# First feed-forward group unit by unit over both token tiles, first weight unit in four pieces

## The diff under test

The transfers are queued as: constants, x of tile 0, x of tile 1, then the first weight unit as four pieces of 256 KB, each with its own semaphore, then the other units. Each piece is split by itself. TensorE does the two tiles of each unit one after the other in the first group, takes the x transposes of both tiles before it, with six warm-up matmuls between them where eighteen followed the first tile's, and enters the loop with g = 1. ScalarE and VectorE have the first round of their loops written out: three units are split, then silu and the gating of both tiles, then the fourth unit.

```diff
@@ load_ffn, group
-                        if stage == "ffn0" and peeled and j == 3:
-                            load_x(1)
-                        load(n0 + j, src, None if peeled else g * 4 + (n0 + j - SLOTS + 1))
                         if stage == "ffn0" and peeled and j == 0:
                             sp.dma_start(squares, squares_in).then_inc(squares_landed, 16)
                             load_x(0)
+                            load_x(1)
+                            for k, landed in enumerate(piece_in + [raw_in[0]]):
+                                sp.dma_start(raw[:, 0, k * 512:(k + 1) * 512], w[k * P:(k + 1) * P, 0:512]).then_inc(
+                                    landed, 16)
+                            continue
+                        load(n0 + j, src, None if peeled else g * 4 + (n0 + j - SLOTS + 1))
@@ ScalarE, ffn_stage
-                with act.Fori(0, G_FULL - 1) as g:
+                if stage == "ffn0":
+                    split_units(n0 + 4, n0 + 7)
+                    filled(act, stage, 0, 0)
+                    silu(0, 512)
+                    filled(act, stage, 0, 1)
+                    silu(1, 512)
+                    split_units(n0 + 7, n0 + 8)
+                    for tok in range(TOKS):
+                        h_high(t0 + tok, (t0 + tok) % 2, 0, tok, 4)
+                with act.Fori(1 if stage == "ffn0" else 0, G_FULL - 1) as g:
@@ ScalarE, start
-            split_units(0, 1)
+            def split_piece(k):
+
+                part = slice(k * 512, (k + 1) * 512)
+                act.wait_ge(piece_in[k] if k < 3 else raw_in[0], 16)
+                act.activation(w_hi[:, 0, part], raw[:, 0, part], ACT.Copy).then_inc(piece_hi if k < 3 else hi_ready, 1)
+
             x_high("start", 0)
+            split_piece(0)
+            x_high("start", 1)
+            for k in range(1, 4):
+                split_piece(k)
             split_units(1, 4)
-            ffn_stage("ffn0", lambda: x_high("start", 1))
+            ffn_stage("ffn0", lambda: None)
@@ VectorE, ffn_stage
-                with dve.Fori(0, G_FULL - 1) as g:
+                if stage == "ffn0":
+                    split_units(n0 + 4, n0 + 7)
+                    gated(i0, 0, 512)
+                    gated(i0 + 1, 1, 512)
+                    split_units(n0 + 7, n0 + 8)
+                    for tok in range(TOKS):
+                        h_low(s0 + tok, (t0 + tok) % 2, 0, tok, 4)
+                with dve.Fori(1 if stage == "ffn0" else 0, G_FULL - 1) as g:
@@ VectorE, start (split_piece likewise, with piece_lo and lo_ready)
-            split_units(0, 1)
             x_low("start", 0)
+            split_piece(0)
+            x_low("start", 1)
+            for k in range(1, 4):
+                split_piece(k)
             split_units(1, 4)
@@ TensorE
+            def first_groups(n0, e0, turn_h):
...
+                pe.wait_ge(acc_free, e0)
+                copied("x", "start", 0, 0)
+                for j in range(4):
+                    for tok in range(TOKS):
+                        if j == 0 and tok == 0:
+                            ins = columns_unit(n0, 0, 0, {k: lambda k=k: piece_ready(k) for k in range(4)})
+                        else:
+                            if j < 2:
+                                copied("x", "start", tok, j)
+                            if j:
+                                pe.wait_ge(lo_ready, n0 + j + 1)
+                            ins = columns_unit(n0 + j, j, tok)
+                        if tok:
+                            ins.then_inc(unit_used, 1)
+                        elif j == 3:
+                            finish(0, ins)
+                group(0, e0 + 2, n0 + 4, range(4), columns_unit,
+                      {1: lambda: turn_h(0, 0, 4), 3: lambda: turn_h(0, 1, 4)})
@@ TensorE, ffn_stage
-                group(0, e0, n0, range(4), columns_unit, None, (*operand, 0), {3: {2: turn_rest}})
-                for part in range(2):
-                    copied(*operand, 1, part)
-                with pe.Fori(0, G_FULL - 1) as g:
+                if stage == "ffn0":
+                    first_groups(n0, e0, turn_h)
+                else:
+                    group(0, e0, n0, range(4), columns_unit, None, (*operand, 0), {3: {2: turn_rest}})
+                    for part in range(2):
+                        copied(*operand, 1, part)
+                with pe.Fori(1 if stage == "ffn0" else 0, G_FULL - 1) as g:
@@ TensorE, start
             warm_up(8)
             pe.wait_ge(x_landed[0], 16)
             turn_wide(("x", "start", 0), x[:, 0, :])
-            warm_up(18)
-
-            def turn_start():
-                pe.wait_ge(x_landed[1], 16)
-                turn_wide(("x", "start", 1), x[:, 1, :])
-
-            ffn_stage("ffn0", turn_start, ("x", "start"), True)
+            warm_up(6)
+            pe.wait_ge(x_landed[1], 16)
+            turn_wide(("x", "start", 1), x[:, 1, :])
+
+            ffn_stage("ffn0", lambda: None, ("x", "start"), True)
```

More of the change, by code:

```diff
@@ L319, in build_program @@
         raw_in = [sem(f"raw_in{i}") for i in range(SLOTS)]
+        piece_in = [sem(f"piece_in{i}") for i in range(3)]
+        piece_hi = sem("piece_hi")
+        piece_lo = sem("piece_lo")
         hi_ready = sem("hi_ready")
@@ L1003, in _, with split_piece @@
             dve.tensor_copy(diag_bf[:], squares[:, P:2 * P]).then_inc(masks_ready, 1)
-            split_units(0, 1)
+            def split_piece(k):
+                part = slice(k * 512, (k + 1) * 512)
+                if k < 3:
+                    dve.wait_ge(piece_hi, k + 1)
+                else:
+                    dve.wait_ge(hi_ready, 1)
+                dve.tensor_tensor(w_lo[:, 0, part], raw[:, 0, part], w_hi[:, 0, part].bitcast(F32),
+                                  ALU.subtract).then_inc(piece_lo if k < 3 else lo_ready, 1)
             x_low("start", 0)
+            split_piece(0)
+            x_low("start", 1)
+            for k in range(1, 4):
+                split_piece(k)
             split_units(1, 4)
-            ffn_stage("ffn0", lambda: x_low("start", 1))
+            ffn_stage("ffn0", lambda: None)
             n0 = UNIT_OF["nsa_in"]
@@ L1367, in group, with piece_ready @@
                 finish(tok, run_units(tok, n0, js, emit, between=between, inner=inner))
+            def first_groups(n0, e0, turn_h):
+                def piece_ready(k):
+                    if k < 3:
+                        pe.wait_ge(piece_lo, k + 1)
+                    else:
+                        pe.wait_ge(lo_ready, 1)
+                pe.wait_ge(acc_free, e0)
[4 more added lines that the diff above has]
+                            ins = columns_unit(n0, 0, 0, {k: lambda k=k: piece_ready(k) for k in range(4)})
+                        else:
+                            if j < 2:
[9 more added lines that the diff above has]
+                      {1: lambda: turn_h(0, 0, 4), 3: lambda: turn_h(0, 1, 4)})
             def ffn_stage(stage, turn_rest, operand, next_x):
```

## The computation

```python
def swiglu(x, w_gate, w_up, w_down):
    return (jax.nn.silu(x @ w_gate) * (x @ w_up)) @ w_down

x = post_norm(x, 0.5 * swiglu(x, ffn1_w_gate[layer], ffn1_w_up[layer], ffn1_w_down[layer]),
              ln_g[layer, 0], ln_b[layer, 0])
```

## Where the time went without the edit

| | |
|---|---|
| median of 3 runs | 1062.58 us (1061.91 to 1068.79) |
| the profiled execution's own time | 1059.66 us |
| its span | 1057.6 us |
| TensorE (PE) busy | 1024.9 us, 97% of the span |
| VectorE, ScalarE busy | 584.1 us, 477.0 us |
| PE busy in 0:5, 5:10, 10:15 us | 0.00, 3.04, 4.27 us |
| DMA rate in 5:10, 10:15 us | 399, 392 GB/s |
| `squares` landed, VectorE's first copy | 6.30 us |
| split of one unit, ScalarE and VectorE mean | 1.91 us, 2.28 us |

### One profiled run, no edit

The page is one execution under the profiler, slowest core; times in us unless marked ns, Lnnn a source line. Parts: engine busy times, 40 slices in busy tenths (PEclk is TensorE's granted clock), DMA queues, the critical chain, the costliest instruction groups (busy, mean ns, idle before and its releaser), DMA issues.

```text
span 1057.6 us, 13204 instructions
## 1 busy us (share of the span) xinstructions
PE 1024.9 (97%) x5262; PEld 862.7 (82%) x5262; DVE 584.1 (55%) x577; ACT 477.0 (45%) x624; POOL 114.9 (11%) x149
## 2 busy tenths in 40 slices
PE   6999999999999999999999999999998899999997
PEld 5888888878888888898888888898877778888885
DVE  4455544674654655454475544463687675455444
ACT  4454433434763554452344434443455545454430
POOL 1000000141920100000012000000023420000000
PEclk9999999999999999999999999999997999999999
DMA  9645646570221666545447654463542156446531
GB/s 348 226 159 198 215 157 211 182 239 1 81 80 41 206 212 214 202 160 199 159 159 236 228 201 170 159 218 141 182 176 80 42 183 215 159 160 213 183 120 40
DMA packets 78651, 178.50 MB, mean 169 GB/s; under 512 B 2992, under 2 KB 12352, under 8 KB 78608
## 3 DMA queue, kind: packets, MB, share of 16 engines
q1 hardware_dynamic: 76128, 169.16, 46.2%
q0 software_dynamic: 2480, 8.72, 2.5%
HBM read 176.82 MB, written 1.05 MB: 168 GB/s over the span
## 4 chain that ended last, share of the span: by engine, by line
PE 90%; DVE 5%; DMA 1%; ACT 1%; issue 1%; POOL 1%; SPq 0%; POOLq 0%; DVEq 0%; ACTq 0%
PE acc L1272 26%; PE acc L1270 26%; PE acc L1271 26%; PE trb L1329 5%; PE acc L1471 2%; DMA raw<-ffn_w_up 1%; PE acc L1450 1%; DVE neg_max L995 1%; DVE xt_lo L859 1%; PE aux L1520 1%; DVE norm_gb L1220 1%; PE aux L1450 1%; POOL y L541 0%; DVE w_lo L849 0%; PE aux L1575 0%
## 5 line engine op out<-in xcount | busy, mean ns | idle before, releaser
L849 DVE TENSOR_TENSOR w_lo<-raw,w_hi 128x2048 fp32r<-128x2048 f32 (+1 forms) x152 | 346.9, 2284 | 216.9 <-ACT w_hi L599 216.7
L599 ACT ACTIVATE w_hi<-raw 128x2048 fp32r<-128x2048 f32 (+1 forms) x153 | 291.7, 1908 | 208.2 <-PE acc L1272 201.2
L1270 PE MATMUL acc<-w_hi,xt_hi 128*128 128x512 f32 (+1 forms) x992 | 378.7, 382 | 3.3 <-DVE xt_lo L859 1.7
L1272 PE MATMUL acc<-w_hi,xt_lo 128*128 128x512 f32 (+1 forms) x992 | 372.0, 375 | 0.0
L1271 PE MATMUL acc<-w_lo,xt_hi 128*128 128x512 f32 (+1 forms) x992 | 371.3, 374 | 0.0
L1270 PEld LDWEIGHTS acc<-w_hi,xt_hi 128*128 128x128 f32 x992 | 186.8, 188 | 36.5 <-issue 4.3
L1272 PEld LDWEIGHTS acc<-w_hi,xt_lo 128*128 128x128 f32 x992 | 186.7, 188 | 34.1
L1271 PEld LDWEIGHTS acc<-w_lo,xt_hi 128*128 128x128 f32 x992 | 187.0, 189 | 31.3
L1272 PE MATMUL acc<-w_hi,ht_lo 128*128 128x512 f32 x352 | 138.7, 394 | 0.0
L1271 PE MATMUL acc<-w_lo,ht_hi 128*128 128x512 f32 x352 | 138.0, 392 | 0.0
L1270 PE MATMUL acc<-w_hi,ht_hi 128*128 128x512 f32 x352 | 137.4, 390 | 0.0
(11 more groups left out here) (182 smaller groups left out, 766.8 us busy)
## 6 DMA issues: line engine op xcount, KB each, us to landing
raw<-ffn_w_gate SPq DMA_DIRECT2D x44, 1024.0 KB, 5.2
raw<-ffn_w_up SPq DMA_DIRECT2D x44, 1024.0 KB, 5.3
raw<-ffn_w_down SPq DMA_DIRECT2D x44, 1024.0 KB, 5.0
raw<-w_kv SPq DMA_DIRECT2D x8, 1024.0 KB, 6.0
raw<-w_in SPq DMA_DIRECT2D x6, 1024.0 KB, 5.3
raw<-w_out_a SPq DMA_DIRECT2D x4, 1024.0 KB, 4.9
raw<-w_q SPq DMA_DIRECT2D x4, 1024.0 KB, 5.3
raw<-w_out_b SPq DMA_DIRECT2D x4, 1024.0 KB, 4.9
```

What stands on the lines that cost most here:

```text
L599: act.activation(w_hi[:, slot, 0:k * c], raw[:, slot, 0:k * c], ACT.Copy).then_inc(hi_ready, 1)
L849: dve.tensor_tensor(w_lo[:, slot, 0:k * c], raw[:, slot, 0:k * c], w_hi[:, slot, 0:k * c].bitcast(F32), ALU.subtract).then_inc(lo_ready, 1)
L1270: pe.matmul(out_ap, s_hi, hi, start=first, stop=False)
L1272: return pe.matmul(out_ap, s_lo, hi, start=False, stop=last)
```

## A guess before measuring

It took TensorE as the bound after about 26 us; 3.9 us won at the start less a 0.6 us new wait gave 1062.6 - 3.3 = 1059.3 us, with 8 in 10 between 1057.2 and 1061.9 us.

## Timing with the edit

Change in run time: -0.42%.

The change makes the kernel faster by 0.4%: 1058.13 us (median of 15 runs, 1055.61 to 1062.24) against 1062.55 us (15 runs, 1059.3 to 1068.79). The ratio is 0.9958, 95% interval 0.9942 to 0.9973, which is 2.9 to 6.2 us. Run once more beside fresh runs of before, the same kernel gave 0.9951 (0.9931 to 0.9971).

The account below looks back on a forecast made before the run.

Parts of the forecast that it names:

- Where the bound lies: After about 26 us TensorE is the bound, busy 11.00 of 11 us, so only what the start wastes can be won.
- The early start: At the kernel's start: real matmuls begin near 9.5 us, wait for the second piece, run on from about 11.7 us.
- The starving ends: First group: each unit feeds TensorE 5.5 us, above 2.3 us for a split and 2.7 us for a load.
- The end of the first group for both tiles: Tile 0 and tile 1 of the first group end near 33 us, 3.9 us earlier.
- old end: In the kernel before, tile 0 and tile 1 of the first group end near 36.8 us.
- The new wait for silu of tile 0: First group: silu stands behind three units' splits and its table load, a new wait of about 0.6 us.
- The slow clock at the start: TensorE's clock starts slow, with only six warm-up matmuls and gaps before real work; may cost 1 to 2 us.
- the sum: First group ends 3.9 us earlier, less a new wait of about 0.6 us: net gain about 3.3 us.
- the old starving: In the kernel before, tile 0 starves for weights twice after the first projection matmul, 0.73 and 0.87 us.
- Nothing later can give more, for TensorE stays full: After the start, the rest of the kernel adds nothing to the net gain of about 3.3 us.

## Afterwards

### Why the prediction was right, and where it missed

The main cause of the measured 0.4% is that TensorE starts its projection matmuls earlier and, after one wait of 1.01 us, is kept fed. The first of them comes at 9.25 instead of 11.10 us, and the three later waits (0.73, 0.87 and 0.49 us) and the eight transposes between them are out of its stream. The gain stands at 3.65 us when the second group's silu begins (45.24 against 48.89 us) and is 3.68 and 3.78 us at the first layer norm in two pairs of traces. It needs both the pieces and the order. The early pieces with the old tile order measured 0.9995 of before, the new order with a whole first unit 1.0004, against 0.9958 together, for each without the other leaves TensorE a wait (2.54 or 4.60 us) that it pays for again in a low clock. The wait itself weighs more than the clock: with the pieces and the old order, and the wait filled with small matmuls so that the clock stayed up, the first layer norm still came 2.4 us later than in the changed kernel (191.97 against 189.53 us). All these kernels also load x ahead of the weights; no run took that back, so its share is not known.

- **Where the bound lies.** The forecast said that TensorE is full after 26 us and that only the start can be won. The traces bear this out: what is won by 49 us (3.65 us) is still there at the first layer norm (3.68 us).
- **The early start.** Forecast: real work near 9.5 us, a wait for the second quarter of the first weight unit behind tile 1's parts of x, and a run from 11.7 us. Measured: 9.25 and 11.61 us, and in a second trace 9.44 and 11.69 us.
- **The starving ends.** Forecast: each unit now feeds TensorE 5.5 us, above the 2.7 us of its load and the 2.3 us of its split. Measured: no wait for weights between 11.61 and 32.63 us, with the DMA at the same rate as before (387, 360 and 394 GB/s against 388, 356 and 398).
- **The end of the first group for both tiles.** Forecast: 3.9 us earlier. Measured: silu of tile 1 at 33.05 instead of 37.55 us, 4.5 us; before had by then also done four transposes of h, which took 0.4 us of TensorE's stream, so 4.1 us. The forecast's old end (36.8 us) left these transposes out.
- **The new wait for silu of tile 0, mis-sized.** Forecast: 0.6 us, for silu now stands behind the splits of three more units and its table load. Measured: 0.17 us. The last of the three splits began on ScalarE at 28.13 us, and the table load and silu ran while TensorE was still in the last unit of tile 1.
- **The slow clock at the start.** Forecast: perhaps 1 to 2 us less gain. That loss did not come: the run began at 11.61 us for 11.7. The first two steps took 0.58 and 0.37 us instead of 0.23, about 0.5 us, and fell into the wait for the second piece. The slow transposes did count, for the second piece's split stands behind tile 1's parts of x and these behind its transposes: in the second trace these took 1.67 instead of 1.94 us, and the low part of the second piece began 2.96 instead of 3.22 us after their start. What a start at full clock would give was not run.
- **The low clock after a wait, the price that the sum lacked.** The forecast counted the old starving at its face value and the low clock only before the first matmul. With the pieces but the old order, a wait of 2.54 us was followed by eight matmuls 0.43 us apart, and filling the wait with small matmuls made the way from the second unit's first matmul to silu of tile 0 1.59 us shorter. With a whole first unit, the clock fell in a wait of 4.60 us, and filling it made the way from the first projection matmul to silu of tile 1 2.26 us shorter. In the kernel before (waits up to 0.87 us) and in the change (1.01 us and 1.31 us in two traces) the granted clock stayed 1.00, so the sum for the full change came out without this term. The forecast is right in size partly because the two parts were made together; for either alone its way of counting would have promised a gain that did not come.
- **"Nothing later can give more, for TensorE stays full", missed.** TensorE stayed full, but not at full clock. In the first trace of after it fell to 0.65 between 236 and 240 us, and 3.17 of the 3.68 us won were lost between the first and the third layer-norm step against before; in the second trace 1.58 us were, with one fall of the clock in place of two. No term of the forecast stands for this. The profiled executions of before had no such fall, but both were 2.6 to 2.9 us faster than the median of before, and the timed runs of before reach from 1059.3 to 1068.8 us. So what the later falls do to the median of either kernel is not known; that the timed gain (2.9 to 6.2 us) holds the whole 3.7 us in spite of them was luck as far as the forecast goes.

The time came out at 1058.13 us for a forecast of 1059.3, and the gain at 4.4 us for 3.3. Up to the first layer norm the gain is 3.7 us for 3.3, a difference as large as that of the silu wait (0.4 us). The other 0.7 us of the total is not located in the traces and is well inside the interval.

The Trainium skill, "TensorE: Matmul & The Clock Gate", section "Loop structure matters more than you think", says that the loop nest decides whether matmuls stay at the full clock. The traces agree for one pair: with the same pieces and loads, the old nest had a granted clock of 0.66 from 15 to 20 us and the new one 1.00. They do not bear it out as the whole cause: the new nest with a whole first unit had 0.69 there, and the old nest with small matmuls in its wait 1.00.

### What to carry to other kernels

Where the first weights arrive slower than one tile uses them up, let each weight unit serve all tiles before the next is needed: here a unit then lasts 5.5 us instead of 2.7, against some 2.7 us for its load and 1.9 and 2.3 us for its two splits. An earlier start can be lost in the next wait: a start 2.31 us earlier was worth 0.1 us at the first layer norm when TensorE then waited 2.54 us and its clock fell, and one 1.85 us earlier was worth 1.2 us when small matmuls kept the clock up. So check the granted clock right after each new wait, and change the order and the granularity together. For gains of a few microseconds, compare an early landmark of two traces as well as the total, since later falls of the clock (3.2 us here) can hide most of the gain, and look where the profiled execution stands among the timed ones.

### What the runs showed of the hardware that was not expected

- The granted clock reads 1.00 over the first 9 us, yet eight transposes took 1.95 us (before) and 1.97 us (after) there against 1.03 us later, nearly twice as long. So at the start it is the durations that point to the low level, and not the clock column.
- After a wait of 2.54 us, with one of 1.12 us shortly before it, the granted clock went to 0.50 for about 3 us. It was still 1.00 during the wait and fell only when matmuls ran again (0.63 from 16 to 17 us). In the wait of 4.60 us before a whole first unit it fell while TensorE idled (0.63 from 11 to 12 us). After a wait of 1.31 us it stayed at 1.00.
- The distance from the first to the third `rstd` (a step of each layer norm) was 146.1 us in four traces without the pieces (two of before, two with a whole first unit: 146.12, 146.10, 146.07, 146.11) and 147.6 to 149.3 us in the four with them (149.29, 147.68, 147.60, 149.28). In steps of one microsecond these four have two, one, one and two falls of the clock to 0.50 there, all while TensorE was busy without a gap. The stretch lies 200 us behind the changed code. Why the clock falls there in one set and not in the other stays open: no run separated the pieces from what else shifts with them, and each kernel has one or two traces.
- The eight traces differ from one another mainly in three places: up to the first `rstd`, from there to the third, and from the seventh to the ninth, which holds the fall behind 800 us and took 94.4 to 95.1 us in five of them and 97.5 us in the other three (the pieces with the old order, plain and filled, and the whole first unit, plain). The way from the third to the seventh is 419.7 to 419.9 us in all eight. So the totals of single traces differ by late falls of the clock as much as by the change.
- Six traces share their first two transfers, yet the first transpose of x began at 4.58, 4.62, 5.04, 5.12, 5.37 and 5.46 us, in the last four after a wait for x. So the starts of two single traces can't be compared more finely than that. The two traces of after are 0.33 us apart there and 0.19 us the other way round at the first `rstd`.
